# Splitting the second tile's scaling into four parts, early transposes, and a gate sum from high and low parts

## The diff under test

TensorE transposes the first four blocks of the first tile as soon as that tile is scaled, and waits for the second tile afterwards. The second tile is scaled in four parts of 512 columns instead of two of 1024, and TensorE waits for each part. For the gate sum ScalarE copies `acc` to float32r (`acc_h`), VectorE copies the ones to float32r and subtracts in place (`acc_l`), and TensorE does two float32r products for each of four banks in place of one float32 product.

```diff
--- before.py
+++ after.py
@@ -150,6 +150,9 @@
         yt = at("yt", O_M + 16 * KB, [P, 2, D])
         evt2 = at("evt2", O_M + 36 * KB, [P, 4, SEQ])
         hx2 = at("hx2", O_HX, [P, KD, 512], f32r)
+        acc_h = at("acc_h", O_RC + 24 * KB, [P, D], f32r)
+        acc_l = at("acc_l", O_ACC, [P, D], f32r)
+        ones_r = at("ones_r", O_M + 52 * KB, [P, P], f32r)
         hf = at("hf", O_M, [P, FFN // P, SEQ])
         ft = at("ft", O_M + 44 * KB, [P, 4, 512])
         hs = at("hs", O_RC + 16 * KB, [P, 4, 512], f32r)
@@ -220,10 +223,11 @@
 
         j_act, j_dve, j_pe = sem("j_act"), sem("j_dve"), sem("j_pe")
         j_cols, j_mod, j_x, w_half = sem("j_cols"), sem("j_mod"), sem("j_x"), sem("w_half")
+        j_xn0 = sem("j_xn0")
         j_sum, j_xn, w_sq = sem("j_sum"), sem("j_xn"), sem("w_sq")
         n_pe, n_act, n_dve = sem("n_pe"), sem("n_act"), sem("n_dve")
         f_act, f_add, f_up = sem("f_act"), sem("f_add"), sem("f_up")
-        g_silu = sem("g_silu")
+        g_silu, s_hi, s_lo = sem("g_silu"), sem("s_hi"), sem("s_lo")
         f_silu, f_dve, s_grow = sem("f_silu"), sem("f_dve"), sem("s_grow")
         hs_hi, hs_lo = sem("hs_hi"), sem("hs_lo")
         e_act, e_dve = sem("e_act"), sem("e_dve")
@@ -912,6 +916,9 @@
 
             for j in range(4, 20):
                 gate_up(NG // 2 - 1, j)
+                if j == 4:
+                    act.wait_ge(a2_done, 128)
+                    nc.scalar.activation(acc_h[:], acc[:], ACT.Copy).then_inc(s_hi, 1)
                 if j in (13, 14):
                     hidden_high(j - 13, j - 13)
             for j in range(4, 8):
@@ -1385,6 +1392,10 @@
                 cols = slice(1024 * half, 1024 * (half + 1))
                 return V.tensor_scalar(xn[:, t, cols], x1[:, t, cols], st[:, 26 + t:27 + t], None, MUL)
 
+            def scaled_part(part):
+                cols = slice(512 * part, 512 * (part + 1))
+                return V.tensor_scalar(xn[:, 1, cols], x1[:, 1, cols], st[:, 27:28], None, MUL)
+
             dve.wait_ge(ev_act, N_GRP["w"][0] + 1)
             V.tensor_scalar(st[:, 16:18], st[:, 12:14], 1.0 / D, EPS, MUL, ADD).then_inc(j_sum, 1)
             dve.wait_ge(w_half, 1)
@@ -1403,7 +1414,7 @@
             dve.wait_ge(j_act, 2)
             link(V.reciprocal(st[:, 26:27], st[:, 24:25]))
             scaled(0, 0).then_inc(f_dve, 1)
-            scaled(0, 1)
+            scaled(0, 1).then_inc(j_xn0, 1)
             dve.wait_ge(w_sq, 3)
             gated_quarter(1536)
             dve.wait_ge(j_act, 3)
@@ -1424,8 +1435,8 @@
             add_part(37, 36, st[:, 37:38]).then_inc(j_sum, 1)
             dve.wait_ge(j_act, 6)
             link(V.reciprocal(st[:, 27:28], st[:, 25:26]))
-            scaled(1, 0).then_inc(j_xn, 1)
-            scaled(1, 1).then_inc(j_xn, 1)
+            for part in range(4):
+                scaled_part(part).then_inc(j_xn, 1)
             dve.wait_ge(mm_done, NM)
             for m in range(KD // 2):
                 dve.wait_ge(n_act, 2 * m + 2)
@@ -1480,6 +1491,10 @@
 
             for j in range(4, 20):
                 gate_up(NG // 2 - 1, j)
+                if j == 6:
+                    dve.wait_ge(s_hi, 1)
+                    V.tensor_copy(ones_r[:], ones)
+                    V.tensor_tensor(acc_l[:], acc[:], acc_h[:].bitcast(f32), SUB).then_inc(s_lo, 1)
                 if j == 14:
                     dve.wait_ge(j_pe, 1)
                     dve.wait_ge(s_row[2], 16)
@@ -1934,18 +1949,23 @@
                                        4 * q + kq == KD - 1)
                 ins.then_inc(mm_done, 1)
 
+            def turn_xn(j, tiles):
+                for t in tiles:
+                    ins = turn(bank(4 + j % 4)[:, P * t:P * (t + 1)], xn[:, t, P * j:P * (j + 1)],
+                               ident)
+                return ins
+
+            pe.wait_ge(j_xn0, 1)
+            pe.wait_ge(j_dve, 5)
+            pe.wait_ge(j_act, 2)
+            for j in range(4):
+                turn_xn(j, (0,))
             for j in range(KD):
-                if j % 8 == 0:
-                    pe.wait_ge(j_xn, j // 8 + 1)
-                if j == 0:
-                    pe.wait_ge(j_dve, 5)
-                    pe.wait_ge(j_act, 2)
+                if j % 4 == 0:
+                    pe.wait_ge(j_xn, j // 4 + 1)
                 if j >= 4:
                     pe.wait_ge(n_act, j - 3)
-                for t in range(2):
-                    ins = turn(bank(4 + j % 4)[:, P * t:P * (t + 1)], xn[:, t, P * j:P * (j + 1)],
-                               ident)
-                ins.then_inc(n_pe, 1)
+                turn_xn(j, (1,) if j < 4 else (0, 1)).then_inc(n_pe, 1)
                 if j in (5, 9, 13):
                     ffn_unit(j // 4 - 1, first=True)
             for j in range(3, 8):
@@ -1959,10 +1979,12 @@
             for j in range(16):
                 ffn_unit(j, NG // 2 - 2)
                 if j == 11:
-                    pe.wait_ge(a2_done, 128)
+                    pe.wait_ge(s_lo, 1)
                     pe.wait_ge(f_up, NG - 1)
                     for q in range(4):
-                        ins = mm(bank(q), ones, acc[:, 512 * q:512 * (q + 1)], start=True, stop=True)
+                        cols = slice(512 * q, 512 * (q + 1))
+                        mm(bank(q), ones_r[:], acc_h[:, cols], start=True, stop=False)
+                        ins = mm(bank(q), ones_r[:], acc_l[:, cols], start=False, stop=True)
                     ins.then_inc(j_pe, 1)
 
             def down(kts, it=None):
```

## What the kernel has to compute

```python
sh1, sc1, g1, sh2, sc2, g2 = modulation(c[:, None, :], w_ada[layer], b_ada[layer])
...
x = x + g1 * rmsnorm(mixer(hx, s_f, s_b, GRID_W, mix_p), norm_post_mix[layer])
hx = rmsnorm(x, norm_pre_ffn[layer]) * (1.0 + sc2) + sh2
x = x + g2 * rmsnorm(swiglu(hx, ffn_gate[layer], ffn_up[layer], ffn_down[layer]),
                     norm_post_ffn[layer])
```

## Where the time went without the edit

| what | value |
|---|---|
| median of 3 runs | 1625.83 us (1625.36 to 1626.21) |
| the profiled execution's own time | 1625.28 us |
| its span | 1623.5 us |
| granted TensorE clock, mean | 0.995 |
| TensorE matmul busy | 1587.5 us (98%) |
| VectorE busy | 1101.5 us (68%) |
| ScalarE busy | 749.4 us (46%) |
| TensorE's share of the chain that ended last | 92% |

### One profiled run, no edit

One profiled execution on the slowest core, in us unless ns is written; L12 is line 12 of the kernel. 1 busy time (PEld: TensorE's weight loads), 2 busy tenths in 40 slices (PEclk: granted clock), 3 DMA queues, 4 the chain that ended last, 5 costly groups with the idle time before them and its releaser, 6 DMA issues.

```text
span 1623.5 us, 22521 instructions
## 1 busy us (share of the span) xinstructions
PE 1587.5 (98%) x8524; PEld 1302.6 (80%) x8524; DVE 1101.5 (68%) x1320; ACT 749.4 (46%) x901; POOL 81.0 (5%) x156
## 2 busy tenths in 40 slices
PE   6999999999999999999998999999999999999998
PEld 3556677888888888888887888888888888888886
DVE  3677777678789868778777666666666555555556
ACT  5442326643444434444446544555545544444444
POOL 0011120000000000100000000000000000000000
PEclk9999999999999999999999999999999999999999
DMA  9989958666577768966885777777776665565653
GB/s 332 327 299 379 326 191 280 187 202 202 178 244 222 229 200 267 297 225 217 292 298 178 233 237 231 244 230 235 237 234 198 186 191 197 193 193 192 194 193 121
DMA packets 264769, 377.74 MB, mean 233 GB/s; under 512 B 14161, under 2 KB 223420, under 8 KB 263164
## 3 DMA queue, kind: packets, MB, share of 16 engines
q1 hardware_dynamic: 243008, 297.57, 58.2%
q0 software_dynamic: 20800, 78.91, 14.3%
q10 hardware_dynamic: 892, 0.33, 0.1%
HBM read 372.57 MB, written 4.19 MB: 232 GB/s over the span
## 4 chain that ended last, share of the span: by engine, by line
PE 92%; DVE 3%; DMA 2%; ACT 1%; issue 1%; ACTq 0%; DVEq 0%
PE ps L1664 39%; PE ps L1671 19%; PE ps L1679 9%; PE ps L1681 8%; PE ps L1680 8%; PE ps L1604 2%; DMA a2k<-in_w_ada 1%; DVE acck L1048 1%; PE ps L1803 1%; PE ps L1815 0%; PE ps L1594 0%; PE ps L1841 0%; DVE lo L1116 0%; PE ps L1766 0%; PE ps L1833 0%
## 5 line engine op out<-in xcount | busy, mean ns | idle before, releaser
L1441 DVE TENSOR_TENSOR lo<-raw,hi 128x1024 fp32r<-128x1024 f32 x252 | 308.3, 1224 | 247.9 <-ACT hi L879 247.5
L1664 PE MATMUL ps<-hx,hi 128*128 128x512 f32 x1392 | 438.0, 396 | 1.5 <-DVE lo L1441 0.8
L879 ACT ACTIVATE hi<-raw 128x1024 fp32r<-128x1024 f32 x252 | 266.7, 1060 | 317.0 <-PE ps L1671 203.9
L625 ACT ACTIVATE hi<-raw 128x1024 fp32r<-128x1024 f32 x224 | 236.6, 1060 | 277.9 <-PE ps L1671 163.9
L1664 PE MATMUL ps<-hxc,hi 128*128 128x512 f32 x1088 | 346.0, 399 | 0.0
L1116 DVE TENSOR_TENSOR lo<-raw,hi 128x1024 fp32r<-128x1024 f32 x224 | 269.5, 1220 | 67.3 <-ACT hi L625 67.2
L1671 PEld LDWEIGHTS ps<-hx,lo 128*128 128x128 f32 x1408 | 264.5, 188 | 62.5
L1671 PE MATMUL ps<-hx,lo 128*128 128x256 f32 x1408 | 276.6, 278 | 0.0
L1671 PEld LDWEIGHTS ps<-hxc,lo 128*128 128x128 f32 x1088 | 204.4, 188 | 48.3
L1664 PEld LDWEIGHTS ps<-hx,hi 128*128 128x128 f32 x1392 | 212.0, 189 | 2.8 <-DVE lo L1441 1.0
L1671 PE MATMUL ps<-hxc,lo 128*128 128x256 f32 x1088 | 213.9, 278 | 0.0
(11 more groups left out here) (323 smaller groups left out, 1685.8 us busy)
## 6 DMA issues: line engine op xcount, KB each, us to landing
raw<-in_w_in SPq DMA_DIRECT2D x160, 512.0 KB, 4.6
a2raw<-in_w_ada POOLq DMA_DIRECT2D x96, 512.0 KB, 5.1
raw<-in_ffn_gate SPq DMA_DIRECT2D x88, 512.0 KB, 4.4
raw<-in_ffn_up SPq DMA_DIRECT2D x88, 512.0 KB, 4.4
raw<-in_ffn_down SPq DMA_DIRECT2D x88, 512.0 KB, 4.6
ada_raw<-in_w_ada SPq DMA_DIRECT2D x64, 512.0 KB, 10.1
a2k<-in_w_ada POOLq DMA_DIRECT2D x32, 512.0 KB, 6.7
raw<-in_w_out SPq DMA_DIRECT2D x32, 512.0 KB, 5.3
```

The costliest lines, as they stand in the source:

```text
L625: nc.scalar.activation(high_of(uu), raw[:, slot_of(uu), :], ACT.Copy).then_inc(hi_done, 1)
L879: nc.scalar.activation(hi[:, slot, :], raw[:, uu % RING, :], ACT.Copy).then_inc(hi_done, 1)
L1441: V.tensor_tensor(lo[:, uu % RING, :], raw[:, uu % RING, :], hi[:, uu % 4, :].bitcast(f32), SUB).then_inc(lo_done, 1)
L1664: mm(bank(b + t), (hi[:, uu % 4, :] if w_h is None else w_h)[:, c0:c0 + P], feat[:, k, :], start=first, stop=False)
```

## On the chip

Run time stayed within half a per cent, down by 0.17%.

The kernel takes 1623.81 us with the change (median of 17 runs, 1620.75 to 1626.79) against 1626.06 us before (17 runs beside them, 1623.58 to 1629.24). The ratio is 0.9983 with a 95% interval of 0.9975 to 0.9991, so it is faster by 1.5 to 4.1 us, 2.8 us by the ratio. The profiled execution took 1624.39 us.

The account below looks back on a forecast made before the run. The prediction took TensorE as idle until the second tile is scaled and as the busy engine at the closing gate. Gains of 0.6 + 1.6 = 2.2 us off 1625.83 us gave 1623.6 us, range 1622.0 to 1625.2 us.

Parts of the forecast that it names:

- The gate sum would save 1.6 us: Closing gate: eight float32r products take about 1.9 us on TensorE in place of 3.43 us, so 1.6 us go.
- The price of a float32r product: Closing gate: two products of the same width take 0.47 us in the chain, so eight take about 1.9 us.
- The added copy on ScalarE and subtraction on VectorE would be absorbed: Closing gate: copy of about 1.9 us and subtraction of 2.28 us should not hold up TensorE; ScalarE works three units ahead.
- The strongest way to slower: Closing gate: the two added passes, 1.9 + 2.3 us, stall TensorE once, giving about 1627.8 us.
- The first product of the channel sub-layer would come 0.7 us earlier: Channel sub-layer start: first scaled part some 0.39 us, one transpose some 0.35 us, so the first product starts 0.7 us earlier.
- 0.6 us of that would last to the end: Channel sub-layer start: of about 0.7 us, 0.6 us counted because half clock before 877 us may catch the first product.

## Afterwards

### Why the prediction was right in its time and its direction, and which term of its sum missed

The main cause of the measured gain is the gate sum. The eight float32 passes over `acc` held TensorE, the busy engine there, for 3.43 us; the eight float32r products hold it for 1.85 us. In each of the six profiles with the new sum the kernel's last part, from ScalarE's table load ahead of unit 4 of the FFN (near 890 us) to the end, is 732.27 to 732.37 us long, and in both profiles with the old sum it is 733.94 us. That is about 1.6 us, and nothing behind the sum takes it back. With the gate sum alone the kernel took 1623.06 us beside 1625.56 us (ratio 0.9987, 0.9976 to 0.9998).

Point by point:

- **The gate sum would save 1.6 us.** Right: about 1.6 us. The price of a float32r product was taken from products of the same width in the profile before (two in 0.47 us), and that held. One reading beside it does not: the record of the next product starts at 1364.53 us, 0.03 us and not 0.43 us behind that of the last pass. The passes themselves start 0.43 us apart, and the chain gives 3.43 us for the eight, so the sum is not touched.
- **The added copy on ScalarE and subtraction on VectorE would be absorbed.** Right: they took 1.90 and 2.29 us at about 1333 and 1340 us, and TensorE waited for nothing there. The strongest way to slower, one stall for both, did not come.
- **The first product of the channel sub-layer would come 0.7 us earlier.** Right in its direction, too large in size. Counted from the last root of the norm between the sub-layers (the ScalarE instruction whose result scales the second tile), it came after 4.01 against 4.49 us, 0.48 us earlier. A part of 512 columns took 0.50 us on the chain, not half of the 0.77 us of a 1024-column part; one transpose took 0.49 us, not half of the 0.70 us of two. The two differences, 0.27 and 0.21 us, make the 0.48 us. Both estimates halved a row whose time did not halve with the work.
- **0.6 us of that would last to the end.** This is the term that missed, as far as the profiles go. The prediction took off 0.1 us for the clock, as if it would be full again at 877.0 us as before. In the three profiles with the early transposes (the whole change twice, and the kernel before with the transposes and the four parts) the clock stood at half for 10.2 us, in the three without them (two with the halves as before, one with the four parts) for 6.8 us, and it was full again 7.3 to 9.8 us after the last root against 4.0 to 5.9 us. The first FFN unit (a weight matrix passes in such units) then runs wholly or mostly at half, so that the table load comes 18.20 to 19.36 us after the root against 16.92 to 17.85 us. In place of a gain of 0.6 us the two profiles of the whole change show a loss of 0.8 to 2.1 us against the two with the old order and the halves.
- **How far that holds beyond the profiles.** Not for every run. By the mean granted clock of the timed runs, the 30 with early transposes lie below the 76 without by 0.00025 (standard error 0.0002), where 3.4 us more at half clock in each would make 0.0010 by estimate. So the split of the six profiles is cleaner than that of the runs, and what the early start is worth on average, a small loss or a small gain, stays open.

What the profiles show of the cause: with the early transposes TensorE goes from its idle time into eight transposes, then a gap of 0.63 us, then products; between the first four and the next four its weight loads pause for 0.48 us and its matmul records for 0.1 us. With the old order it goes into twelve transposes with no gap, and 0.33 us later into the products. With the four parts but the old order the clock was full 2.9 us after the first transpose. With the whole change and six small products put into the idle time it was full before the first FFN product, and the table load came 16.55 us after the root; over 24 runs with six or ten such products the mean granted clock is 0.9958, against 0.9946 over the 30 runs with the early transposes alone. So work put into the idle time shortens the time at half clock, and the stage follows it. The gaps as the reason for the longer time at half are argued, not shown: no run closed them alone, and the average over the timed runs speaks against a loss of this size in every run.

What stays open: the whole time does not resolve this stage. Taking the transposes and the four parts alone, the kernel took 1626.21 us beside 1625.56 us (ratio 1.0005, 0.9994 to 1.0015), which holds a loss of 2.4 us and a gain of 1 us. Six small products in the idle time saved 2.07 us and more of the stage in their profile, ten saved 1.22 us and more; their ratios are 0.9994 and 0.9997, no better than the whole change; why is not known. Most of the scatter comes from ahead of the change: in eight profiles the last root began anywhere from 871.4 to 875.4 us with identical work ahead of it, and the runs of the kernel before spread from 1620.5 to 1629.6 us. By its two profiles the whole change should gain 1.6 us less 0.8 to 2.1 us, and its own ratio says 1.5 to 4.1 us, so these do not meet. The ratios of the five kernels with the new sum, 0.9983, 0.9987, 0.9997, 0.9994 and 0.9987, have the mean 0.9990, which is 1.7 us, the size of the gate sum; this is an average over kernels that differ, not a test. That 1623.81 us came so close to the forecast 1623.6 us is partly luck: one term held, the other is not borne out, and the scatter is larger than the second.

### What to carry to other kernels

Where TensorE is the busy engine, a float32 product over data that is ready early can be had as float32r products of a high and a low part; price it by rows of the same width, and check that the engines that make the parts have the idle time. An earlier start behind an idle time of TensorE is not a gain by its length: count what the first work costs at half clock, and whether small products in the idle time would have the clock full by then. When an effect is a thousandth of the kernel (1.6 us) and the runs scatter over 9 us, measure the stage between two fixed instructions in several profiles. Three profiles of each kind can still mislead, so hold what they say of the clock against the mean granted clock of all timed runs.

### What the runs showed of the hardware

- The clock can fall to half (1.2 GHz) while TensorE is busy by its records. In the kernel before, 32 one-column products of the column sums filled 866.4 to 870.0 us with a granted clock of 1.00, and it fell at about 870.1 us. In the kernel with the transposes and four parts alone they began at 869.5 us and the clock fell at about 872.4 us, a microsecond before they were over. With the gate sum alone it fell only at about 873.7 us, 1.4 us after their end.
- Float32 transposes can bring the clock back. In the kernel with the gate sum and the four parts it rose from half to full at about 878.7 us, before the first FFN product at 878.98 us, with nothing but twelve transposes behind the idle time. The Trainium skill, "TensorE: Matmul & The Clock Gate", Part 4: PE-mode transpose, says that full clock does not engage for transpose mode, as it does not count as busy in the same way; this run shows otherwise for float32 transposes.
- The return is not at a fixed distance from the restart: in two profiles of one and the same kernel it came 7.1 and 8.7 us after the first transpose behind the idle time. Both stood at half for 10.2 us; what differed is when the clock fell, 2.0 and 0.5 us ahead of the last root. The Trainium skill, "TensorE: Matmul & The Clock Gate", Part 1: The HAM clock gate, says that the number of products at half clock varies from run to run; these two profiles agree.
- A float32 product of 128 columns is two passes in the trace, a float32 transpose of that size is one (ten products gave 20 records, four transposes gave 4).
